# Two attention passes rearranged by function, value tiles moved between their heads, and an expert ring of 13 places

## The diff under test

**Expert ring.** 13 places instead of 9: 9 in the arena as before, two in `slot[0]` and `slot[1]`, two in `ada_home`. For their first tile of a layer the slots wait until block 1's last tiles were read (`slot_free`), the `ada_home` places for all gather copies. After the experts the slots are only given back to the weight stream when `moe_free` says so.

**Input projection.** Only the 8 query and key tiles (`QK_T`) are projected before attention; the host puts the 4 value tiles behind them in the stream. Each of their 8 halves is multiplied in one of the 8 items of the attention loop (`value_half`), in bank `lin[1]`, with its high and low part made in that item too. The transposed maps all go through `lin[0]`.

**Stick-breaking heads.** The mask is now additive, -1e30 on the scaled scores (`MASKED`), in one pass (`sb_scaled`). In the loop ScalarE makes exp(-|z|) (`sb_decay`: Abs, Exp). Only after the loop come the logarithms, in four instructions over two heads each (`sb_log`), VectorE's softplus = max(z, 0) + log (`sb_softplus`), TensorE's sums with a matrix that now has the diagonal in it (`sb_sums`), VectorE's z minus sum (`sb_exponents`), and four Exp over two heads each (`sb_weights`). The pass that masked the weights is gone.

**Differential heads.** Their outputs stay in `lin[0]` and `lin[1]`; ScalarE squares them, and the inverse root is Exp(-0.5 Ln(...)) on ScalarE, instead of Sqrt and VectorE's reciprocal. One pass multiplies by it and by `DIFF_GAIN`. 

**Output projection.** It begins with the halves of the differential heads, when `x_hi` of these is there (`mixt_hi`); the stick-breaking heads' value matmuls (`sb_values`) stand behind the first half tile, and ScalarE writes their high parts straight from PSUM.

Core of the diff:

```diff
-MOE_SLOTS = 9
+MOE_SLOTS = 13
+MOE_HOME, MOE_RING, MOE_X = 9, 2, 2
+assert MOE_HOME + MOE_RING + MOE_X == MOE_SLOTS
...
-        moe_slot = [flat(56 + 8 * i, 8) for i in range(MOE_SLOTS)]
+        moe_slot = [flat(56 + 8 * i, 8) for i in range(MOE_HOME)] + [slot[i][:, :] for i in range(MOE_RING)]
+        moe_slot += [ada_home[:, i, :] for i in range(MOE_X)]
...
                 s = i % MOE_SLOTS
                 sp.wait_ge(moe_free[s], l * MOE_ROUNDS + i // MOE_SLOTS + 1)
+                if i < MOE_SLOTS and s >= MOE_HOME + MOE_RING:
+                    sp.wait_ge(gather_out, l * KC + KC)
+                elif i < MOE_SLOTS and s >= MOE_HOME:
+                    sp.wait_ge(slot_free[s - MOE_HOME], (l + 1) * (TILES1 // SLOTS) + 1)
                 sp.dma_start(moe_slot[s], w_moe[at]).then_inc(moe_loaded[s], 16)
...
+                    if l >= 1 and j < MOE_RING:
+                        sp.wait_ge(moe_free[MOE_HOME + j], l * MOE_ROUNDS + 1)
                     block1_tile(l, j)
...
+                def value_half(v, a):
+                    bank = lin[1]
+                    if a == 0:
+                        if v >= 1:
+                            pe.wait_ge(lin_free, units + (QK_T + v + LB))
+                        mm(bank[:, :], zeros[:, :], zero_row, start=True, stop=False)
+                    outs = [(bank[:, th * T:(th + 1) * T],
+                             [(slice(k * T, (k + 1) * T),
+                               [x_parts[:, q, 4 * a + k, th * P:(th + 1) * P] for q in range(2)])
+                              for k in range(KC // 2)]) for th in range(TH)]
+                    half_tile(rings, 2 * (QK_T + v) + a, 0, pairs, outs, False, x_first=True)
+                    if a == 1:
+                        mm(bank[:, :], zeros[:, :], zero_row, start=False, stop=True).then_inc(values_done, 1)
...
+                def att_turn(d):
+                    pe.wait_ge(att_ready, l * 8 + d + 1)
                     if d >= 1:
...
+                        pe.wait_ge(tr_out, l * 8 + d)
+                    for kb in range(d // DH + 1):
+                        last = nc.tensor.transpose(lin[0][:, kb * P:(kb + 1) * P],
                                                    ATT[d % 2][:, 0, kb * P:(kb + 1) * P], ident[:, :])
                     last.then_inc(tr_done, 1)
+                for d in range(8):
                     if d + 2 < 8:
                         scores(d + 2)
...
+                        sb_scores(d + 2)
+                    value_half(d // 2, d % 2)
+                    if d >= 1:
+                        att_turn(d - 1)
+                att_turn(7)
                 pe.wait_ge(tr_out, l * 8 + 8)
+                pe.wait_ge(lin_free, units + IN2_T + LB)
                 for h in range(DH):
...
+                    o = lin[h // 2][:, h % 2 * T:(h % 2 + 1) * T]
                     mm(o, DV[:, 0, h * P:(h + 1) * P], ATT_T[:, h, 0, :], start=True, stop=False)
...
+                    last = mm(o[:, P:T], DV[:, 1, h * P:(h + 1) * P], ATT_T[:, h, 1, P:T], start=False, stop=True)
                 last.then_inc(dpv_done, 1)
...
+                sb_sums(0)
+                sb_sums(1)
                 pe.wait_ge(dsq_ready, l + 1)
                 for q in range(2):
...
+                    last = mm(acc[:, q, :], ones[:, :], DSQ[:, 2 * q:2 * q + 2, :], start=True, stop=True)
                 last.then_inc(dss_done, 1)
+                for hh in range(2, SH):
+                    sb_sums(hh)
...
+                pe.wait_ge(dln_ready, l + 1)
                 residual()
...
+                for k in range(KC):
+                    if k % 4 == 0:
+                        pe.wait_ge(mixt_hi if k == 0 else mixt_split, l + 1 if k == 0 else l * 2 + 2)
+                    half_tile(rings, 2 * J_WO + k, 0, pairs,
+                              token_outs(lambda th: [x_parts[:, q, k, th * P:(th + 1) * P] for q in range(2)]),
+                              False, (mixt_split, l * 2 + 1) if k == 0 else None, x_first=True)
+                    if k == 0:
+                        pe.wait_ge(wl_ready, l * SH + SH)
+                        sb_values(0)
+                        sb_values(1)
...
+                def sb_decay(hh):
+                    act.wait_ge(zs_ready, l * SH + hh + 1)
+                    A(LS[:, hh], ZS[:, hh], ACT.Abs)
                     act.drain()
...
+                    A(LS[:, hh], LS[:, hh], ACT.Exp, scale=-1.0)
+                def sb_log(q):
+                    pair = slice(2 * q, 2 * q + 2)
+                    A(LS[:, pair], LS[:, pair], ACT.Ln, bias=1.0).then_inc(l1_ready, 1)
+                def sb_weights(q):
+                    pair = slice(2 * q, 2 * q + 2)
+                    act.wait_ge(wl_ready, l * SH + (2 * q + 2))
+                    A(WW[:, pair], WW[:, pair], ACT.Exp).then_inc(ww_ready, 1)
                 for d in range(8):
...
+                    if d >= 2 and d % 2 == 0:
+                        values_out(d // 2 - 1)
+                    soft(d)
+                    sb_decay(d)
                     if d >= 1:
...
+                        high_part(rings, 2 * QK_T + d + 1, 0, pairs)
+                    if d >= 2:
+                        move(d - 2)
+                values_out(3)
+                move(6)
+                act.drain()
+                sb_log(0)
+                move(7)
+                sb_log(1)
                 act.wait_ge(dpv_done, l + 1)
...
+                for q in range(2):
+                    last = A(DSQ[:, 2 * q:2 * q + 2], lin[q][:, :].rearrange("p (c t) -> p c t", c=2), ACT.Square)
+                last.then_inc(dsq_ready, 1)
+                sb_log(2)
+                sb_log(3)
+                act.wait_ge(dss_done, l + 1)
+                A(DRS, accT[:, 0:4, :], ACT.Ln, scale=1.0 / (2 * HD), bias=EPS_COL).then_inc(dln_ready, 1)
+                act.drain()
+                A(DRS, DRS, ACT.Exp, scale=-0.5).then_inc(drs_ready, 1)
+                for q in range(4):
+                    sb_weights(q)
                 for w4 in range(2):
                     act.wait_ge(spv_done, l * 2 + w4 + 1)
...
+                    A(x_hi[:, 4 + 2 * w4:6 + 2 * w4], sb_bank[w4][:, :].rearrange("p (c t) -> p c t", c=2),
+                      ACT.Copy).then_inc(spv_hi, 1)
+                for c in range(2 * J_WO + 1, 2 * J_WQ + 2):
+                    high_part(rings, c, 0, pairs)
...
                 def sb_scaled(hh):
                     dve.wait_ge(z_done, l * SH + hh + 1)
...
+                    STT(ZS[:, hh], sb_bank[hh % 2][:, 0:SW], HD ** -0.5, MASKED, ALU.mult, ALU.add).then_inc(zs_ready, 1)
+                def sb_softplus(q):
+                    pair = slice(2 * q, 2 * q + 2)
+                    dve.wait_ge(l1_ready, l * (SH // 2) + (q + 1))
+                    STT(LS[:, pair], ZS[:, pair], 0.0, LS[:, pair], ALU.max, ALU.add).then_inc(sp_ready, 1)
+                def sb_exponents(q):
+                    for hh in (2 * q, 2 * q + 1):
+                        dve.wait_ge(sums_done, l * SH + hh + 1)
+                        TT(WW[:, hh], ZS[:, hh], sb_bank[hh % 2][:, 0:SW], ALU.subtract).then_inc(wl_ready, 1)
                 for d in range(8):
+                    shifted(d)
                     sb_scaled(d)
...
                     if d >= 1:
...
+                        combined(d - 1)
+                    low_part(2 * QK_T + 1 + d, QK_T + (d + 1) // 2, number)
+                combined(7)
+                dve.drain()
+                sb_softplus(0)
+                sb_softplus(1)
+                sb_exponents(0)
+                sb_softplus(2)
+                sb_exponents(1)
+                sb_softplus(3)
+                sb_exponents(2)
+                sb_exponents(3)
+                dve.wait_ge(drs_ready, l + 1)
+                for q in range(2):
+                    STT(MIXT[:, 2 * q:2 * q + 2], lin[q][:, :].rearrange("p (c t) -> p c t", c=2), DIFF_GAIN,
+                        DRS[:, 2 * q:2 * q + 2], ALU.mult, ALU.mult)
+                dve.drain()
+                V.tensor_copy(x_hi[:, 0:4, :], MIXT[:, 0:4]).then_inc(mixt_hi, 1)
+                dve.drain()
+                TT(x_lo[:, 0:4, :], MIXT[:, 0:4], x_hi[:, 0:4, :].bitcast(F32), ALU.subtract).then_inc(mixt_split, 1)
                 for w4 in range(2):
...
+                    dve.wait_ge(spv_hi, l * 2 + w4 + 1)
```

More of the change, by code:

```diff
@@ L64 @@
 IN2_T, WO_T, WQ_T, KEY_T, U_T = 12, 4, 8, 1, NK // 2
-VALUE_TILES = (4, 5, 10, 11)
+QK_T = 8
+VALUE_TILES = range(QK_T, IN2_T)
 J_WO = IN2_T
@@ L262, in program @@
         ZS, LS, WW = (flat(70 + 12 * i, 12).rearrange("p (g t) -> p g t", g=SH) for i in range(3))
[L263 removed]
+        MASKED = flat(106, 2)[:, 0:SW]
+        EPS_COL, DIFF_GAIN = lamb[:, 12:13], lamb[:, 6:7]
         LAM_PRODUCTS = arena[:, 127, 0:2 * HD]
@@ L445, in _ @@
                         expert_tile(l, i, (l * NE + e) * 3 + q)
+            for s in range(MOE_RING):
+                sp.wait_ge(moe_free[MOE_HOME + s], L * MOE_ROUNDS + 1)
```

(15 more changed lines are left out.)

180 lines of the change are left out of this document (46 added, 134 removed).

## The program it belongs to

```python
act = silu(einsum("td,edh->teh", t, w_g)) * einsum("td,edh->teh", t, w_u)
out = out + einsum("teh,ehd->td", act * combine[:, sl, None], w_d)
```

```python
sc = where(dist >= 0, dq @ dk * scale - slopes * dist, -inf)
p = softmax(sc);  attn = p[:, :, 0] - lam * p[:, :, 1];  diff = attn @ dv
z = sq @ sk * scale                       # stick-breaking heads
log_fail = where(dist > 0, log_sigmoid(-z), 0)
log_later = cumsum(log_fail, reverse=True) - log_fail
w = where(dist > 0, exp(log_sigmoid(z) + log_later), 0);  sb = w @ sv
diff = diff * rsqrt(mean(diff ** 2) + eps) * subln_g * (1 - lambda_init)
h = layer_norm(alpha * h + concat([diff, sb]) @ w_o)
```

## Where the time went without the edit

| | us |
|---|---|
| median of 3 runs | 3276.63 (3272.48 to 3277.98) |
| profiled execution, its own time | 3276.35 |
| its span | 3274.7 |
| TensorE busy | 3012.3 (92%) |
| VectorE busy | 1828.7 (56%) |
| ScalarE busy | 1272.3 (39%) |
| GpSimd busy | 35.7 (1%) |
| DMA, mean over the span | 203 GB/s |

### Profiler output for the unedited kernel

The page is one execution under the profiler, slowest core; times in us unless marked ns, Lnnn a source line. Parts: engine busy times, 40 slices in busy tenths (PEclk is TensorE's granted clock), DMA queues, the critical chain, the costliest instruction groups (busy, mean ns, idle before and its releaser), DMA issues.

```text
span 3274.7 us, 50771 instructions
## 1 busy us (share of the span) xinstructions
PE 3012.3 (92%) x17885; PEld 2405.5 (73%) x17885; DVE 1828.7 (56%) x3548; ACT 1272.3 (39%) x2128; POOL 35.7 (1%) x77
## 2 busy tenths in 40 slices
PE   6987999797999786899999999999689999999998
PEld 4773444585444384899999888878589999988886
DVE  3533221553222247489789655554749969965555
ACT  0021111121111145444477544444534457754444
POOL 0000000000000010000000000001000000000000
PEclk9998999897999995999999999999699999999999
DMA  8745998643899540345433455544034553345553
GB/s 331 296 193 221 421 421 362 241 174 141 338 421 421 244 163 7 135 170 183 167 142 130 148 186 189 183 166 170 1 142 173 184 178 127 131 152 187 187 184 128
DMA packets 91714, 666.24 MB, mean 203 GB/s; under 512 B 10336, under 2 KB 10336, under 8 KB 10656
## 3 DMA queue, kind: packets, MB, share of 16 engines
q1 hardware_dynamic: 90864, 660.65, 53.1%
q0 software_dynamic: 544, 2.42, 0.2%
q10 hardware_dynamic: 144, 1.05, 0.1%
HBM read 663.03 MB, written 1.05 MB: 203 GB/s over the span
## 4 chain that ended last, share of the span: by engine, by line
PE 79%; DMA 8%; DVE 7%; ACT 2%; issue 2%; DVEq 1%; SPq 0%; ACTq 0%
PE acc L572 23%; PE lin L572 18%; PE duo L572 9%; DMA arena<-w_moe 7%; PE lin L534 6%; PE lin L746 5%; PE acc L991 3%; PE duo L777 3%; PE duo L534 2%; PE acc L791 2%; PE acc L606 1%; PE duo L523 1%; DVE w_lo L1396 1%; DMA arena<-w_ada 1%; PE lin L670 1%
## 5 line engine op out<-in xcount | busy, mean ns | idle before, releaser
L1042 ACT ACTIVATE w_hi<-slot 128x1024 fp32r<-128x1024 f32 x608 | 642.7, 1058 | 625.3 <-PE acc L572 419.5
L1396 DVE TENSOR_TENSOR w_lo<-slot,w_hi 128x1024 fp32r<-128x1024 f32 x608 | 743.3, 1223 | 217.2 <-ACT w_hi L1042 202.3
L572 PE MATMUL acc<-w_hi,x_parts 128*128 128x512 f32 x2176 | 557.5, 398 | 14.6 <-DVE x_parts L1726 14.6
L572 PEld LDWEIGHTS acc<-w_hi,x_parts 128*128 128x128 f32 x2176 | 411.7, 189 | 115.3 <-issue 15.0
L572 PE MATMUL lin<-x_parts,w_hi 128*128 128x256 f32 x3392 | 452.5, 286 | 22.6 <-DVEq L1731 11.7
L572 PEld LDWEIGHTS lin<-x_parts,w_hi 128*128 128x128 f32 x3392 | 426.7, 191 | 24.1 <-issue 19.4
L746 PE MATMUL lin<-arena 128*64 128x512 f32 x1248 | 313.4, 600 | 20.1 <-DMA arena<-w_moe 17.2
L572 PE MATMUL acc<-w_lo,x_parts 128*128 128x512 f32 x1088 | 299.8, 397 | 0.0
L1393 DVE TENSOR_TENSOR x_parts<-arena,x_parts 128x256 fp32r<-128x256 f32 x256 | 109.0, 426 | 320.8 <-ACT x_parts L1047 320.8
L746 PEld LDWEIGHTS lin<-arena 128*64 128x64 f32 x1248 | 108.5, 137 | 191.3 <-issue 142.6
L572 PEld LDWEIGHTS acc<-w_lo,x_parts 128*128 128x128 f32 x1088 | 205.7, 189 | 50.3
(11 more groups left out here) (355 smaller groups left out, 3020.9 us busy)
## 6 DMA issues: line engine op xcount, KB each, us to landing
slot<-wstream SPq DMA_DIRECT2D x348, 1024.0 KB, 4.8
arena<-w_moe SPq DMA_DIRECT2D x234, 1024.0 KB, 16.6
arena<-w_ada SPq DMA_DIRECT2D x28, 1024.0 KB, 9.0
ada_home<-w_ada SPq DMA_DIRECT2D x20, 1024.0 KB, 7.6
xT<-x_in POOLq DMA_DIRECT2D x1, 1024.0 KB, 10.1
out<-xT ACTq DMA_DIRECT2D x1, 1024.0 KB, 3.9
par<-params POOLq DMA_DIRECT2D x2, 270.0 KB, 9.1
invc<-inv_count POOLq DMA_DIRECT2D x1, 512.0 KB, 14.5
```

The costliest lines, as they stand in the source:

```text
L572: return mm(out_, a, b, start=start, stop=stop)
L1042: last = A(w_hi[c % 2][:, :], slot[j % SLOTS][:, (c % 2) * HALF:(c % 2 + 1) * HALF], ACT.Copy)
L1396: TT(w_lo[c % 2][:, :], slot[j % SLOTS][:, (c % 2) * HALF:(c % 2 + 1) * HALF], w_hi[c % 2][:, :].bitcast(F32), ALU.subtract).then_inc(slot ...
```

## Forecast, written ahead of the run

Bounds: TensorE in the projection, a TensorE-VectorE-ScalarE chain in the heads, DMA for part of the experts. Sum: 3276.35 - 19.9 (ring) - 61.5 (attention stages) + 0.4 (setup) = 3195.3 us; forecast's own range 3182 to 3208, wider range 3180 to 3226.

## Measured

Change in run time: -2.6%.

The changed kernel takes 3188.18 us (median of 4 runs, 3186.96 to 3189.98) against 3275.09 for the kernel before on the same chip: a ratio of 0.9735, 95% interval 0.972 to 0.9749. The forecast was 3195.3, its own range 3182 to 3208. The profiled execution took 3187.45 us, its span is 3185.8.

The account below looks back on a forecast made before the run.

Parts of the forecast that it names:

- Ring: Experts of block 1: 13 places land each tile 10.0 us earlier until the DMA-paced part ends; both layers -19.9 us.
- Stage: Block 2, projection's end to output projection's end: 100.3 us a layer, against 107.8 and 106.1 before, with 24.1 taken over.
- Heads: Eight attention heads of block 2: four at 6.3 us and four at 5.65, sum 47.8 us.
- the tail: Between heads and output projection, TensorE in series: last turn, differential value matmuls, sums, squares, residual; 22.2 us, lower clock expected.
- Output projection: End of the stage: 25.3 us, from 25.0 now, first half tile 2.5 cheaper, stick-breaking value matmuls adding 2.8.
- First value half at the lower level: First head: thin scores drop TensorE's clock, so the first value half costs 2.2 us more, bounds 0 and 2.8.
- The price of the rival: Heads: Abs or Square brings its own table, loads before and behind Abs cost 20.5 us a layer, 3236 us; chance 7%.
- The clock in the heads: Rival: clock keeps falling inside the heads, TensorE becomes the pace, 9 to 17 us a layer, 3213 to 3230; chance 14%.
- these holes: TensorE's idle time in the old heads: busy 35.35 of 56.8 us, waiting 20.7 us for VectorE's attention rows.
- that chain: Old heads: no engine full, so a chain between TensorE, VectorE (45.77 us busy) and ScalarE (42.18) sets the pace.
- the new ring: Changed heads: ScalarE and VectorE hand over shifted scores, exponentials, decay, high and low part in turn; 6.3 us a head.
- the signs named for a right forecast: Trace signs, including heads 5.6 to 6.3 us apart, clock above 0.9 there, fewer table loads, expert stage 10 us shorter.

Follow-up runs that it names:

- e5: The changed kernel with a one-column Ln behind each head's decay on ScalarE, bringing two more table loads a head: 3211.45 us in a single run.

## Review

### Why the prediction was right, point by point

- **Ring**, -10.0 a layer: measured -9.9 and -9.9, and -19.0 us alone. Right with its reason: two slots are filled early (the idle stretch now moves 42 GB/s), the DMA waits begin 80 us later (344 and 424), every refill is four tile times ahead.
- **Stage**, 100.3 us: 99.5 and 99.2. Its parts: head start 2.8 (1175.0 to 1177.82; forecast 2.75). Heads, to the last turn's wait, 48.6 (1177.82 to 1226.38; 47.8, which put the last turn in the tail). The fourth head, a short one, is 5.20 us (1195.36 to 1200.56; 5.65), those with two key blocks 5.94 (6.3), one of them 6.71. The first takes only 2.75, as nothing is ahead of it; the second and third 7.19 and 7.60 us (1180.57 to 1187.76 to 1195.36). So the sum of the short heads came out at 22.7 for 22.6 by errors that cancel, which is luck. The second head is held up by the value half at the lower level; in the third, the copy of the value bank, which stands ahead of the exponentials, holds ScalarE up until that bank's second half is done (1190.87, 4.52 us of wait). Differential value matmuls 5.3 (4.84), squares 1.88 (1.98), head sums 0.87 to 1.26 us each (1.25), residual stage 4.4 (4.6), last turn to the first of the value matmuls 1.4 (0.8). Output projection 27.4 (25.3): 1.63 of it is the hole that I had not seen. Small errors of both signs.
- **First value half at the lower level**: 5.3 us (1181.19 to 1186.5) instead of 3.0, as forecast.
- **Tables**: none beside Abs or Square, three a layer between lambda and the layer norm. The price of the rival, 20.5 us a layer for loads before and behind Abs, was not tested: e5 puts its loads elsewhere. That trace agrees with the Trainium skill, "ScalarE: Activation LUTs", section "Table sets: the hidden batching unit", by which abs is in every set. Its section "What ACT_TABLE_LOAD costs" has a drain of 1.38 us on top of a load; the rows don't show one: the load took 1.28 and the Ln behind it began 0.02 us later (1207.90, 1209.20 above).
- **The clock in the heads**: the rival was partly right. In the heads of layer 0 the clock fell once more (0.73 at 1208), in those of layer 1 not (1.00 from 2214 to 2250). The fall at 1228 (0.50) is the one that the forecast's tail has. The half tile in the fall at 1208 took 3.58 us for its first 16 matmuls instead of 2.2. Its own head was covered by the ring (1206.50 to 1212.44, as long as the one before it); the bank's copy came later by it, and the next head was 6.71 us long, 0.8 more. The rival's price was 9 to 17 us a layer. The Trainium skill, "TensorE: Matmul & The Clock Gate", section "A second HAM failure mode: psum-queue depth-cycling", tells of an oscillation of the clock with short pauses between groups of matmuls. The traces agree in part at most: TensorE paused 1 to 1.3 us before three groups of scores in either layer, and the clock fell behind them in layer 0 alone, once.
- **Over the forecast.** 7 us more than forecast were gained: 2.4 in the two stages, about 5 in block 1 outside the experts and in the projection's starts (the first projection matmul came 25.0 us earlier, 1151.59 to 1126.62, of which the ring's experts are 19.8). The 5 are no part of a mechanism: unchanged code of block 1 alone moves that start by 8 us from profile to profile (1124.4 to 1132.3), and the attention alone and the ring alone add up to 3 less than the change.
- **What failed** is this sentence: "Whatever work of the full projection can be put into these holes is free, as long as it does not lengthen that chain." In the same text the new ring contains high part 1.06 and low part 1.23, so the work did lengthen it; I never worked out the heads without them. By my own terms that is 8 x 2.29 = 18 of the 24 us given back; the run shows 24.7, since without the weights the heads fall to TensorE's 2.84 us, below the 4.0 that I would have said. The sum was right because both sides of this were in it; the reason given for the gain was wrong. What gains is the passes by function: 3186.5 without any moved tile. Of the signs named for a right forecast, heads 5.6 to 6.3 us apart holds for three of eight, and the granted clock of the heads, 0.90 in either layer, is at its bound; the others were seen.

### What to carry to other kernels

Work that is put into an engine's idle time comes with helpers on the engines that made it idle: cost the chain with and without them, and place them where those engines wait (one high part moved by a few instructions was worth 14.6 us, one misplaced copy 21, both over two layers). Where a change has several parts, put each back alone, since a sum that comes out right does not say which part earned it. In a stream paced by DMA, each further place that can be filled ahead was worth one tile time (2.5 us), no more.

### What the runs showed of the hardware that I had not expected

With the value tiles in the projection, TensorE ran scores and turns nearly without gaps from 1208 to 1220 us (busy 3.97, 4.00 and 4.00 of 4 us), and the granted clock was 0.50 throughout, the lower of its two levels, 1.2 GHz; it had fallen at 1204 to 1208, behind the first, thin scores (1.91 us busy of 3.00). There a score group of 128 x 256 takes 1.22 us, at the upper level 0.70. The same scores between value halves ran mostly at 1.00. I had expected work without gaps to bring the upper level back, as it came back behind the first value half in the change (0.50 from 1180 to 1184, 1.00 from 1188). What makes these stretches different no run here tells.
